# Two prompt attentions: score matmuls of 64 rows in pairs, value products of 64 columns, no bias tables

### Which function is being tuned?

```
def masked_softmax(s, mask, axes):
    s = jnp.where(mask, s.astype(jnp.float32), -1e30)
    m = jnp.max(s, axis=axes, keepdims=True)
    p = jnp.where(mask, jnp.exp(s - m), 0.0)
    return p / jnp.maximum(jnp.sum(p, axis=axes, keepdims=True), 1e-30)

def diff_attn(q, k, v, qpos, kpos, lam, slopes):        # 4 heads, c = 2 components of 64
    s = jnp.einsum('bthcd,bshcd->bhcts', q, k).astype(jnp.float32) * (HD ** -0.5)
    s = s - slopes[None, :, None, None, None] * dist.astype(jnp.float32)[None, None, None]
    p = masked_softmax(s, valid[None, None, None], -1)
    a = p[:, :, 0] - lam * p[:, :, 1]
    return jnp.einsum('bhts,bshe->bthe', a.astype(v.dtype), v)

def gate_nsa(g, o_c, o_s, o_w):                         # 8 heads, 2 key/value heads
    return g[..., 0:1] * o_c + g[..., 1:2] * o_s + g[..., 2:3] * o_w
```

### What was edited?

- q is loaded without zeros and scaled on GpSimd, by the factor over the slope; VectorE's score read multiplies by the slope and takes the table causal (causal_w, causal_c) itself. The bias tables go, with ScalarE's work on them.
- Scores are matmuls over 64 rows. In prompt_diff component 0 uses rows 0 to 63 and component 1 rows 64 to 127, for each 512 columns one after the other in the queue. In prompt_nsa a unit takes the selected part of one key/value head and the window and compressed part of the other, so that the two lie in different halves; a pair of units covers both heads.
- prompt_diff: VectorE makes the ratio of the second factor to the first and one combine; the reciprocal of the first sum goes into ScalarE's copy_o. TensorE's order for n becomes: turn of n - 2, scores of n, values of n - 2; VectorE's: scores 0 of n, reciprocals of n - 1, scores 1 of n, ratio and combine of n - 1.
- prompt_nsa: value matmuls with 64 columns; the compressed part is padded to 128 rows with zeros and turned and multiplied as 128 rows. The six products of a pair of units are multiplied by their shares in one VectorE instruction (mix), and GpSimd adds them. TensorE's order for n: scores of n, turn 0 of n - 2, window values of n - 3, turn 1 and selected values of n - 2.
- Both stages are written out without loops.

```diff
@@ -706,33 +706,28 @@
-                sp.dma_start(q[0:HD, j, 0, :], G.z[Z_DQ + h, 0:HD, 0:SEQ]).then_inc(head_in[j], 16)
-                sp.dma_start(q[HD:P, j, 1, :], G.z[Z_DQ + h, HD:P, 0:SEQ]).then_inc(head_in[j], 16)
+                sp.dma_start(q[:, j, :], G.z[Z_DQ + h, :, 0:SEQ]).then_inc(head_in[j], 16)
+        @block.gpsimd
+        def _(pool):
+            for h in range(DIFF_H):
+                j = h % 2
+                pool.wait_ge(head_in[j], 48 * (h // 2 + 1))
+                pool.tensor_scalar(q[:, j, :], q[:, j, :], -HD ** -0.5 / d_slope[h], None, ALU.mult).then_inc(q_scaled, 1)
...
+            def scores(n):
+                h, i = n // TILES, n % TILES
+                if i == 0:
+                    pe.wait_ge(q_scaled, h + 1)
+                for c in range(2):
+                    wait(pe, biased[c], n)
+                m = (i + 1) * P
+                for n0 in range(0, m, 512):
+                    w = min(512, m - n0)
+                    for c in range(2):
+                        part = slice(c * HD, (c + 1) * HD)
+                        last = pe.matmul(G.ps[:, 2 * c + n0 // 512, 0:w], q[part, h % 2, i * P:(i + 1) * P], k[part, h % 2, n0:n0 + w],
+                                         start=True, stop=True)
+                last.then_inc(s_ready, 1)
...
+            def turn(n):
+                pe.wait_ge(combined, n + 1)
...
+            for n in range(N + 2):
+                if n >= 2:
+                    turn(n - 2)
+                if n < N:
+                    scores(n)
+                if n >= 2:
+                    values(n - 2)
...
+            def negated_scores(n, c):
+
...
+                m = (i + 1) * P
+                dve.wait_ge(s_ready, n + 1)
                 if c == 0:
-                    dve.wait_ge(t_ready, g * U + max(u - 3, 0))
-                    dve.wait_ge(combined, g * U + max(u - 3, 0))
-                dve.memset(carrier[:, 2 * u + c:2 * u + c + 1], 0.0)
-                dve.tensor_tensor_reduce(out=probs[:, u % 4, c, 0:n], in0=G.ps[:, 2 * c:2 * c + 2, :].rearrange("p a n -> p (a n)")[:, 0:n],
-                                         in1=bias[:, j, SEQ - n:SEQ], scale=1.0, scalar=3e38, op0=ALU.add, op1=ALU.min,
-                                         accum_out=nmax[:, u % 4, c:c + 1]).then_inc(biased[c], 1)
-
-            def combine(g, u):
-
-                n = (u % TILES + 1) * P
-                p0, p1 = probs[:, u % 4, 0, 0:n], probs[:, u % 4, 1, 0:n]
+                    wait(dve, t_ready, n - 3)
+                dve.memset(carrier[:, 2 * n + c:2 * n + c + 1], 0.0)
+                dve.tensor_tensor_reduce(out=probs[:, n % 4, c, 0:m], in0=G.ps[:, 2 * c:2 * c + 2, :].rearrange("p a n -> p (a n)")[:, 0:m],
+                                         in1=G.causal[:, SEQ - m:SEQ], scale=d_slope[h], scalar=3e38, op0=ALU.add, op1=ALU.min,
+                                         accum_out=nmax[:, n % 4, c:c + 1]).then_inc(biased[c], 1)
+
+            def invert(n):
                 for c in range(2):
-                    dve.wait_ge(exped[c], g * U + u + 1)
-                dve.reciprocal(inv[:, u % 4, :], total[:, u % 4, :]).then_inc(inverted, 1)
-                dve.wait_ge(inverted, g * U + u + 1)
-                dve.tensor_scalar(p0, p0, inv[:, u % 4, 0:1], None, ALU.mult).then_inc(scaled, 1)
-                dve.tensor_tensor(inv[:, u % 4, 1:2], inv[:, u % 4, 1:2], G.nlam[:], ALU.mult).then_inc(weighed, 1)
-                dve.wait_ge(scaled, g * U + u + 1)
-                dve.wait_ge(weighed, g * U + u + 1)
-                dve.scalar_tensor_tensor(p0, p1, inv[:, u % 4, 1:2], p0, ALU.mult, ALU.add).then_inc(combined, 1)
-
-            with dve.Fori(0, rounds) as g:
-                for u in range(U + 1):
-                    if u < U:
-                        negated_scores(g, u, 0)
-                    if u >= 1:
-                        combine(g, u - 1)
-                    if u < U:
-                        negated_scores(g, u, 1)
+                    dve.wait_ge(exped[c], n + 1)
+                wait(dve, o_copied, n - 3)
+                dve.reciprocal(inv[:, n % 4, :], total[:, n % 4, :]).then_inc(inverted, 1)
+
+            def weigh(n):
+                dve.wait_ge(inverted, n + 1)
+                dve.scalar_tensor_tensor(ratio[:, n % 4:n % 4 + 1], inv[:, n % 4, 1:2], G.nlam[:], total[:, n % 4, 0:1],
+                                         ALU.mult, ALU.mult).then_inc(weighed, 1)
+
+            def combine(n):
+                m = (n % TILES + 1) * P
+                p0, p1 = probs[:, n % 4, 0, 0:m], probs[:, n % 4, 1, 0:m]
+                dve.wait_ge(weighed, n + 1)
+                dve.scalar_tensor_tensor(p0, p1, ratio[:, n % 4:n % 4 + 1], p0, ALU.mult, ALU.add).then_inc(combined, 1)
+
+            for n in range(N + 1):
+                if n < N:
+                    negated_scores(n, 0)
+                if n >= 1:
+                    invert(n - 1)
+                if n < N:
+                    negated_scores(n, 1)
+                if n >= 1:
+                    weigh(n - 1)
+                    combine(n - 1)
 
         @block.scalar
...
+            def copy_o(n):
+                h, i = n // TILES, n % TILES
+                act.wait_ge(pv_done, n + 1)
+                act.activation(G.od[:, i, h * VD:(h + 1) * VD], G.ps[:, 6 + n % 2, 0:VD], ACT.Copy, scale=inv[:, n % 4, 0:1]).then_inc(o_copied, 1)
...
@@ -1766,260 +1763,255 @@
...
+                pool.wait_ge(q_in[g % 2], 32 * (g // 2 + 1))
+                for j in range(KVH):
+                    half = q[j * HD:(j + 1) * HD, g % 2, :]
+                    pool.tensor_scalar(half, half, -HD ** -0.5 / n_slope[j * GRP + g], None, ALU.mult).then_inc(q_scaled, 1)
...
+            for p in range(N // 2):
+                g, i, _ = place(2 * p)
+                out = G.o_n[:, i, g * P:(g + 1) * P].rearrange("p (j d) -> p j d", j=KVH)
+                part = prod[:, p % 2, :, :].rearrange("p (j k) d -> p j k d", k=3)
+                pool.wait_ge(mixed, p + 1)
+                pool.tensor_tensor(out, part[:, :, 0, :], part[:, :, 1, :], ALU.add).then_inc(added, 1)
+                pool.wait_ge(added, 2 * p + 1)
+                pool.tensor_tensor(out, out, part[:, :, 2, :], ALU.add).then_inc(added, 1)
...
+            def scores(n):
+                g, i, (js, jw) = place(n)
...
+                for c in range(2):
+                    wait(pe, biased[c], n)
+                sel, win = slice(js * HD, (js + 1) * HD), slice(jw * HD, (jw + 1) * HD)
...
+                for n0 in range(0, (i + 1) * P, 512):
+                    m = min(512, (i + 1) * P - n0)
+                    last_s = pe.matmul(G.ps[:, n0 // 512, 0:m], q[sel, g % 2, cols], k[sel, 0, n0:n0 + m], start=True, stop=True)
+                    if n0 < w:
+                        m = min(512, w - n0)
+                        pe.matmul(G.ps[:, 2 + n0 // 512, 0:m], q[win, g % 2, cols], k[win, 1, first + n0:first + n0 + m], start=True, stop=True)
+                last_s.then_inc(s_ready[0], 1)
+                pe.matmul(G.ps[:, 3, P:P + NCB], q[win, g % 2, cols], G.ckT[win, NB, :].rearrange("d (a c) -> d c a", c=2),
+                          start=True, stop=True).then_inc(s_ready[1], 1)
...
+            def turn(n, c):
+                _, i, _ = place(n)
+                pe.wait_ge(exped[c], n + 1)
+                if c == 0:
+                    wait(pe, t_copied[1], n)
+                    if n == 0:
+                        pe.wait_ge(tail_cleared, 1)
+                else:
+                    pe.wait_ge(t_copied[0], n + 1)
...
+            def values(n, c):
+                _, i, heads = place(n)
+                p, j = n // 2, heads[c]
+                dims = slice(j * HD, (j + 1) * HD)
+                pe.wait_ge(t_copied[c], n + 1)
+                wait(pe, mixed, p - 1)
+
...
-                    wait(pe, joined, (g * U + (u - 1)) * JOIN)
                     for t in range(i + 1):
-                        pe.matmul(G.ps[:, 6 + u % 2, P:2 * P], sT[:, u % 2, t * P:(t + 1) * P], v[:, 0, t, :], start=(t == 0), stop=(t == i))
+                        last = pe.matmul(out(1), sT[:, n % 2, t * P:(t + 1) * P], v[:, 0, t, dims], start=(t == 0), stop=(t == i))
                 else:
-                    count = wide(u)[0] // P
+                    count = wide(i)[0] // P
                     for t in range(count):
-                        pe.matmul(G.ps[:, 6 + u % 2, 2 * P:3 * P], wT[:, u % 2, t * P:(t + 1) * P], v[:, 1, i + 1 - count + t, :],
-                                  start=(t == 0), stop=(t == count - 1))
-                    pe.matmul(G.ps[:, 6 + u % 2, 0:P], wT[0:NCB, u % 2, count * P:(count + 1) * P], G.cv[:, NB, :],
-                              start=True, stop=True).then_inc(valued, 1)
+                        pe.matmul(out(2), wT[:, n % 2, t * P:(t + 1) * P], v[:, 1, i + 1 - count + t, dims], start=(t == 0), stop=(t == count - 1))
```

(45 more changed lines are left out.)

389 lines of the change are left out of this document (140 added, 249 removed).

### What does the profiler show before the change?

The page is one execution under the profiler, slowest core; times in us unless marked ns, Lnnn a source line. Parts: engine busy times, 40 slices in busy tenths (PEclk is TensorE's granted clock), DMA queues, the critical chain, the costliest instruction groups (busy, mean ns, idle before and its releaser), DMA issues. The chain is left out here.

```text
span 4247.0 us, 65977 instructions
## 1 busy us (share of the span) xinstructions
PE 3621.8 (85%) x24514; PEld 3322.3 (78%) x24514; DVE 1500.9 (35%) x3250; ACT 1081.8 (25%) x2124; POOL 374.9 (9%) x507
## 2 busy tenths in 40 slices
PE   4999999948999539968888877999788399999995
PEld 3999999938999539956665655777688299999994
DVE  5333333270111010024444445555631623232335
ACT  2212121121111010014433345444422321212122
POOL 1000000021000011013232300000000300000001
PEclk7999999978999869979998979999899699999997
DMA  2111111004433363248887711000053111111111
GB/s 78 40 49 40 49 40 46 28 0 133 121 92 92 138 209 119 89 159 312 303 303 287 283 56 40 6 6 6 20 157 114 30 40 41 44 44 44 40 44 42
DMA packets 293885, 401.78 MB, mean 95 GB/s; under 512 B 50197, under 2 KB 222614, under 8 KB 293638
## 3 DMA queue, kind: packets, MB, share of 16 engines
q1 hardware_dynamic: 255654, 309.55, 22.6%
q0 software_dynamic: 24368, 79.26, 5.3%
q10 hardware_dynamic: 13680, 10.72, 0.8%
HBM read 356.17 MB, written 47.27 MB: 95 GB/s over the span
## 5 line engine op out<-in xcount | busy, mean ns | idle before, releaser
L423 PE MATMUL ps<-f_hh,f_wh 128*128 128x364 f32 x2112 | 697.0, 330 | 81.7 <-DVE f_wl L368 81.7
L423 PE MATMUL ps<-f_hl,f_wh 128*128 128x364 f32 x2112 | 696.9, 330 | 0.0
L423 PE MATMUL ps<-f_hh,f_wl 128*128 128x364 f32 x2112 | 696.5, 330 | 0.0
L423 PEld LDWEIGHTS ps<-f_hh,f_wh 128*128 128x128 f32 x2112 | 398.4, 189 | 83.0 <-issue 83.0
L423 PEld LDWEIGHTS ps<-f_hl,f_wh 128*128 128x128 f32 x2112 | 399.0, 189 | 0.0
L423 PEld LDWEIGHTS ps<-f_hh,f_wl 128*128 128x128 f32 x2112 | 398.9, 189 | 0.0
L573 PE MATMUL ps<-pj_hh,pj_wh 128*128 128x364 f32 (+1 forms) x936 | 309.0, 330 | 52.3 <-DVE pj_wl L558 52.3
L443 PE MATMUL ps<-f_uh,f_wl 128*128 128x364 f32 x1056 | 348.6, 330 | 0.0
L443 PE MATMUL ps<-f_ul,f_wh 128*128 128x364 f32 x1056 | 346.6, 328 | 0.0
L443 PE MATMUL ps<-f_uh,f_wh 128*128 128x364 f32 x1056 | 345.9, 328 | 0.0
L368 DVE TENSOR_TENSOR f_wl<-f_raw,f_wh 128x1024 fp32r<-128x1024 f32 x132 | 157.2, 1220 | 506.0 <-ACT f_wh L342 484.6
(11 more groups left out here) (360 smaller groups left out, 5620.3 us busy)
## 6 DMA issues: line engine op xcount, KB each, us to landing
dpage<-cache_diff_kv SPq DMA_DIRECT2D x256, 512.0 KB, 7.4
f_raw<-ffn_w SPq DMA_DIRECT2D x132, 512.0 KB, 4.2
npage<-cache_nsa_kv POOLq DMA_DIRECT2D x256, 128.0 KB, 5.7
z_scratch<-pj_z POOLq DMA_DIRECT2D x38, 546.0 KB
pj_raw<-w_in SPq DMA_DIRECT2D x38, 512.0 KB, 4.2
pages<-cache_nsa_kv SPq DMA_DIRECT2D x96, 128.0 KB, 4.2
pages<-cache_nsa_kv POOLq DMA_DIRECT2D x80, 128.0 KB, 5.5
pages<-cache_nsa_kv ACTq DMA_DIRECT2D x80, 128.0 KB, 5.2
```

Of the source, the lines that this page charges most:

```text
L423: last = pe.matmul(G.ps[:, s + c, 0:CH], w[a][:, j % 3, k * P:(k + 1) * P], h[b][:, k, c * CH:(c + 1) * CH], start=(k == 0 and n == 0), st ...
```

### How fast was the old version?

| | us |
|---|---|
| median of three runs | 4259.23 |
| the profiled execution, its span | 4247.0 |
| prompt_diff, first to last unit's work | 143.8 |
| prompt_nsa, first to last unit's work | 392.6 |
| TensorE busy in the span | 3621.8 |
| VectorE busy in the span | 1500.9 |
| ScalarE busy in the span | 1081.8 |

### Faster or slower?

New time over old: 0.9835, so faster.

The median went from 4255.1 to 4186.1 us, ratio 0.9835 with an interval of 0.9812 to 0.9857. The forecast was 4228, so the direction was right and the gain (69 us) was more than twice the forecast one (31 us, from 4259.2). By the profiled executions the span fell from 4247.0 to

The account below looks back on a forecast made before the run. TensorE was taken as the bound in both stages, in prompt_diff through its queue order. Terms -77.6 - 1 + 25.4 + 1.5 + 21 = -31 gave a span of 4216, plus 12.2 made 4228 us; range 4182 to 4288.

Parts of the forecast that it names:

- prompt_nsa, score steps per 8 units: Score passes per head in prompt_nsa with staggered halves: 102 steps for 148, 10.9 us, saving 4.9 per head.
- prompt_nsa, fill and end: Time of prompt_nsa beyond its eight heads, taken over unchanged from the kernel before: 6.2 us.
- prompt_diff, score steps per head: Score passes per head in prompt_diff with partly overlapping halves: 98 steps for 144, 10.5 us.
- prompt_diff, the clock: TensorE's idles bring half clock for a third of prompt_diff: 21 us more, with zero to 64 possible.
- both starts together: First query scaling moved to GpSimd: 1 us gained at prompt_nsa's start, 1.5 us more at prompt_diff's.
- from span to median: 12.2 us added to the forecast span of 4216, as the earlier median lay that far above its profiled span.
- The step that failed: Scores of both stages: matmuls start in queue order, so one half's (A) second pass runs beside the other's (B) first.
- Both halves start together: Rival for both stages' scores: 28 us less, 4200 us; chance 0.22 shared with the case of the clock kept.
- The serial chain: In prompt_diff VectorE's round, transposes and scores follow one another: 40.8 us per head, stage 169.2 against 143.8, 25.4 more.
- The 31.0 us of waits: TensorE's 38 waits in prompt_nsa for ScalarE's copy go, since window values now stand between the transposes.
- Value products of 64 columns: In prompt_nsa value matmuls of 64 columns in place of 128 gain nothing: 16.4 us per head as before.
- The edges: Row-change edges of 0.2 us each: 3.2 per head in prompt_nsa as before, 1.6 per head in prompt_diff.

Follow-up runs that it names:

- e10: Changed kernel with prompt_nsa's score matmuls queued as all selected columns, then all window columns, then the compressed; one run, 4186.3 us.
- the row of four: First 40 us of prompt_nsa in e13, e10, the changed kernel and e2: granted clock 0.91, 0.85, 0.70, 0.63; units 293.2, 294.8, 299.5, 302.4 us.
- e1: Changed kernel with prompt_diff's scores of n moved ahead of the turn of n - 2; prompt_diff units 133.9 us for 168.9, ratio to before 0.9766.
- e6: Changed kernel with prompt_nsa's window values moved ahead of both turns, so turn 1 follows turn 0; prompt_nsa units 369.0 us for 299.5, ratio to before 1.0007.
- e2: Changed kernel with prompt_diff's score matmuls back at 128 rows, zeros in q; prompt_diff units 188.4 us for 168.9, ratio to before 0.9890.
- e5: Changed kernel with prompt_diff's scores queued as all columns of component 0, then all of component 1; prompt_diff units 163.7 us for 168.9, ratio to before 0.9819.
- e8: e1 with prompt_diff's values a unit later, behind the scores, and ScalarE's copy between its two exponents; prompt_diff units 122.7 us, ratio to before 0.9727.
- e4: Changed kernel with one or two unread 384-column matmuls behind the values of each prompt_diff unit; prompt_diff units 165.5 us for 168.9, ratio to before 0.9830.
- e13: Changed kernel with fifteen unread 512-column matmuls at the start of prompt_nsa; prompt_nsa units 293.2 us for 299.5, ratio to before 0.9829.
- e14: e8 with five unread 512-column matmuls at the start of prompt_diff and fifteen at the start of prompt_nsa; median 4137.0 us, ratio to before 0.9719.

### Why was the prediction right or wrong?

| term, us | forecast | measured | difference |
|---|---|---|---|
| prompt_nsa, score steps per 8 units | 102 | 82 | 20 x 0.107 x 8 = -17 |
| prompt_nsa, 16 units at 82 steps | 2 x (38.6 - 2.1) = 73.0 | 71.7 | x 4 = -5 |
| prompt_nsa, fill and end | 6.2 | 12.7 | +6.5 |
| prompt_diff, score steps per head | 98 | 72 | 26 x 0.107 x 4 = -11 |
| prompt_diff, the clock | 21 | 15.7 | -5.3 |
| prompt_diff, the chain at 72 steps without it | 158.1 | 153.2 | -4.9 |
| both starts together | +0.5 | +1.7 | +1 |
| stages before and behind | 0 | 4.4 | +4 |
| from span to median | 12.2 | 0.7 | -11.5 |

The sum is -43 with what rounding leaves; from 4228 to 4186 it is -42. The overlap (-17 and -11) and the step from span to median make nearly all of it; that the others come to no more than -4 together is luck.

- **The step that failed** is the one on the queue: "If matmuls start in queue order and each half takes one at a time, A's second pass runs beside B's first". Rows 6 show weight loads in queue order, and only of matmuls that share rows; I carried that over to different rows, where it does not hold: both halves started 0.01 us apart, and a matmul started 0.95 ahead of one that stands before it in the queue (e10). The 102 and 98 steps of the forecast are 82 and 72. That is 28 us in the two stages, the very size that the rival "Both halves start together" had. The argument against it, that two passes of the same half are neighbours in the queue, was no argument.
- **The clock in prompt_diff** was there, and 21 was a little high for some 15.7. In prompt_nsa it was missing: the sum took the fill of 6.2 over from before. About 10 us of the 12.7 are half clock, an estimate from the row of four.
- **From span to median** I added the 12.2 that one profiled execution of before happened to lie below its median. Over the fourteen edits (e10 with one run) the median lay from 3.8 below the span to 10.9 above; it is a spread, not a term.
- **The serial chain** of prompt_diff was right: at 72 steps its sum gives 38.0 a head without clock loss, 36.9 were measured, and e1 takes 35 us off the stage by moving one line. So was its sign: prompt_diff is longer by 25 us, hidden in a change that is faster as a whole. That the sum had 25.4 ahead of the clock is luck, since it had too many steps in it and no clock.
- **The 31.0 us of waits** in prompt_nsa went as forecast: e6 brings them back by the order alone. What ScalarE's lost bias tables gave was not tested. Value products of 64 columns gained nothing, as forecast: ten loads of L1901 take 1.20, as those of L1879 do in rows 6.
- **The edges** were 0.4 per unit of prompt_nsa in the sum and measured 0.28; in prompt_diff they were 0.2, as in e2. The Trainium skill, TensorEngine Tiling (Array Packing), section Key Properties, has a change of tiling mode drain TensorE; these tenths are what a change cost here.

### What carries over to other kernels?

Before a queue order is costed, ask which resource each pair of neighbours shares: in e5 and e10 work on different halves of the rows did not wait for the other's place in the queue. An order that puts a step behind the result of the step before it can cost what a faster matmul gives; look at what stands between a producer and its consumer on another engine, and put independent work there (e6, e1, e8). And a stage that an engine enters from idle should be costed at the clock that its first units will be granted.

### What was not expected of the hardware?

- A 64-row matmul of one half started 0.95 us before one of the other half that stands ahead of it in the queue, behind another matmul of its own half (e10).
- Two 64-row matmuls of two passes each ran side by side pass by pass, with starts 0.01 us apart, and 512 columns in both halves took 0.43 per pass, as one 128-row matmul does in rows 6.
- A wait for a copy on another engine cost 0.34 us over the copy itself (e6).
- The time at half clock at the start of prompt_nsa varied from 12 us (e4) to 29 us (e2) between kernels with the same code there, and its units went with it from 294.8 to 302.4. With fifteen products ahead it was 6.8 in one kernel (e13) and 23.9 in another (e14). What sets it stays open.
